# ScalarE's long root block placed behind the first pair's value eviction and LQ copies

### Which function is being tuned?

```python
kk = heads(k * rwkv_k_k)
kk = kk * lax.rsqrt(jnp.maximum(jnp.sum(kk * kk, axis=-1, keepdims=True), 1e-24))
k = k * (1.0 + (a - 1.0) * rwkv_k_a)

def step(S, inp):                       # one token of the recurrence
    r_t, w_t, k_t, v_t, kk_t, a_t = inp
    sa = jnp.einsum('bhvk,bhk->bhv', S, -kk_t)
    S = (S * w_t[:, :, None, :] + sa[..., None] * (kk_t * a_t)[:, :, None, :]
         + v_t[..., None] * k_t[:, :, None, :])
    return S, jnp.einsum('bhvk,bhk->bhv', S, r_t)
```

### What does the change do?

One call of scan_scalar goes two places down. The instructions, their operands and their waits are the same, and no other engine's program changes.

```diff
@@ -2016,9 +2016,9 @@
             grow_scalar(act, 0)
             decay_scalar(act, 0)
             stage_scalar(act, 0)
-            root_scalar(act, 1, 2)
             vtok_scalar(act, 0)
             lq_scalar(act, 0)
+            root_scalar(act, 1, 2)
             key_scalar(act, 1)
             stage_scalar(act, 1)
             y_scalar(act, 0, 0)
```

### What does the profiler show before the change?

One profiled execution on the slowest core, in us unless ns is written; L12 is line 12 of the kernel. 1 busy time (PEld: TensorE's weight loads), 2 busy tenths in 40 slices (PEclk: granted clock), 3 DMA queues, 4 the chain that ended last, 5 costly groups with the idle time before them and its releaser, 6 DMA issues. The chain is left out here.

```text
span 2569.8 us, 48882 instructions
## 1 busy us (share of the span) xinstructions
PE 2457.0 (96%) x18709; PEld 2363.2 (92%) x18709; DVE 1119.5 (44%) x2044; ACT 775.3 (30%) x1587; POOL 1286.3 (50%) x1077
## 2 busy tenths in 40 slices
PE   7999999999999999799989999879999999999997
PEld 6999999999999998588876899769999999999997
DVE  6433333321361574665755552554643333332113
ACT  6443433200120312644336220232433344420002
POOL 2777777655454342133335644005367777765441
PEclk9999999999999999899998999999999999999999
DMA  3433222864132111000122521352143333276411
GB/s 130 159 104 114 99 98 98 277 201 146 46 117 61 45 42 50 2 3 23 40 74 80 183 78 66 120 192 58 42 154 104 105 108 106 98 263 218 147 47 74
DMA packets 282515, 267.99 MB, mean 104 GB/s; under 512 B 13613, under 2 KB 260103, under 8 KB 281488
## 3 DMA queue, kind: packets, MB, share of 16 engines
q1 hardware_dynamic: 226106, 148.56, 19.3%
q10 hardware_dynamic: 56278, 117.60, 12.4%
HBM read 196.04 MB, written 70.07 MB: 104 GB/s over the span
## 5 line engine op out<-in xcount | busy, mean ns | idle before, releaser
L432 POOL TENSOR_TENSOR w_hi<-raw,cst 128x512 fp32r<-128x512 f32 (+2 forms) x222 | 241.4, 1087 | 640.5 <-PE bank L464 489.3
L462 PE MATMUL bank<-chunk_hi,w_lo 128*128 128x344 f32 x1056 | 338.4, 320 | 1.5 <-DVE xa L1270 1.0
L463 PE MATMUL bank<-chunk_lo,w_hi 128*128 128x344 f32 x1056 | 337.5, 320 | 0.0
L464 PE MATMUL bank<-chunk_hi,w_hi 128*128 128x344 f32 x1056 | 337.2, 319 | 0.0
L787 POOL TENSOR_TENSOR slot_lo<-wA,slot_hi 128x512 fp32r<-128x512 f32 x174 | 223.2, 1295 | 165.4 <-ACT slot_hi L782 165.2
L437 POOL TENSOR_TENSOR w_lo<-raw,w_hi 128x512 fp32r<-128x512 f32 (+2 forms) x242 | 275.5, 1139 | 41.2 <-ACT w_hi L429 23.7
L787 POOL TENSOR_TENSOR slot_lo<-wS,slot_hi 128x512 fp32r<-128x512 f32 x168 | 216.9, 1291 | 136.0 <-ACT slot_hi L782 136.0
L462 PE MATMUL bank<-h_hi,w_lo 128*128 128x344 f32 (+1 forms) x744 | 239.8, 322 | 0.0
L464 PE MATMUL bank<-h_hi,w_hi 128*128 128x344 f32 (+1 forms) x744 | 237.6, 319 | 0.0
L463 PE MATMUL bank<-h_lo,w_hi 128*128 128x344 f32 (+1 forms) x744 | 237.4, 319 | 0.0
L886 PE MATMUL bank<-bt_hi,slot_lo 128*128 128x280 f32 x672 | 197.6, 294 | 4.6 <-DVE hl L1190 4.6
(11 more groups left out here) (458 smaller groups left out, 6195.2 us busy)
## 6 DMA issues: line engine op xcount, KB each, us to landing
hid<-hh ACTq DMA_DIRECT2D x44, 516.0 KB, 2.7
hid<-hl ACTq DMA_DIRECT2D x44, 516.0 KB, 3.5
wA<-in_ffn_up SPq DMA_DIRECT2D x88, 256.0 KB, 2.9
wA<-in_ffn_gate SPq DMA_DIRECT2D x86, 256.0 KB, 3.0
chunk_hi<-hid ACTq DMA_DIRECT2D x18, 1032.0 KB, 11.2
chunk_lo<-hid ACTq DMA_DIRECT2D x18, 1032.0 KB, 14.6
raw<-in_ffn_down SPq DMA_DIRECT2D x48, 256.0 KB, 2.8
raw<-in_w_in SPq DMA_DIRECT2D x44, 256.0 KB, 2.8
```

The source lines that it names most:

```text
L432: nc.gpsimd.tensor_tensor(w_hi[part], raw[part], cst[:, C_ONE:C_ONE + 1, 0:ph["width"]].to_broadcast([P, nk, ph["width"]]), ALU.mult)\
L462: nc.tensor.matmul(out, b, hi, start=first, stop=False)
L463: nc.tensor.matmul(out, a, lo, start=False, stop=False)
L464: m = nc.tensor.matmul(out, a, hi, start=False, stop=last)
```

### How fast was the old version?

| what | value |
|---|---|
| time, median of 3 runs (lowest to highest) | 2567.89 us (2567.43 to 2572.41) |
| the profiled execution's own time | 2571.56 us |
| its span in the trace | 2569.8 us |
| TensorE busy over the span | 2457.0 us (96%) |
| ScalarE busy over the span | 775.3 us (30%) |
| VectorE busy over the span | 1119.5 us (44%) |
| TensorE busy from 1053.00 to 1061.00 us, granted clock | 0.76 of 8.00 us, 0.83 |
| TensorE busy from 1061.00 to 1067.00 us, granted clock | 2.79 of 6.00 us, 0.50 |
| TensorE busy from 1076.00 to 1079.00 us, granted clock | 2.30 of 3.00 us, 1.00 |
| TensorE busy from 1079.00 to 1082.00 us, granted clock | 0.00 of 3.00 us, 1.00 |
| TensorE busy from 1082.00 to 1086.00 us, granted clock | 3.58 of 4.00 us, 0.57 |

### What was predicted before the run?

No engine was taken as full where the change acts; a serial round trip between TensorE, ScalarE and VectorE, with ScalarE's program order, bounds it. The sum was 2567.9 + 6.4 + 0.7 = 2575.0 us, range 2571.5 to 2578.0.

### What happened to the run time?

The edit hardly moved the run time (+0.40%).

| what | before | with the change |
|---|---|---|
| time, median of 5 runs each (lowest to highest) | 2567.89 us (2565.47 to 2572.41) | 2578.86 us (2578.07 to 2585.35) |
| the profiled execution's own time | 2571.56 us | 2578.59 us |
| its span | 2569.8 us | 2576.8 us |
| TensorE busy over the span | 2457.0 us | 2457.9 us |
| ScalarE busy over the span | 775.3 us | 776.7 us |

The ratio of the times is 1.0040, with a 95% interval of 1.0028 to 1.0051. The change makes the kernel slower. The busy times hardly move: the same work is done, and the time between its pieces grew.

The account below looks back on a forecast made before the run.

Parts of the forecast that it names:

- The V eviction and the pair products come earlier: Start of the recurrence: the eviction can start at about 1063.85 us, so pair products and LQ copies come about 2.7 us earlier.
- The chain loses 6.4 us net through ScalarE: ScalarE's root block, now behind the LQ copies: first Yl copies come at 1080.4 us instead of 1074.00, 6.4 us lost.
- VectorE and all later levels hang on the first Yl copies: Behind the first Yl copies: the delta product, VectorE's add, pair 1's keys and every later level follow, carrying the 6.4 us.
- The slower clock after the longer idle time costs 0.7 us, by one slow group of products: TensorE's first delta after about 9 us idle: slow by up to 0.8 us, with 0.7 us added.
- The sum starts from 2567.9 us: Base of the forecast: the kernel before at 2567.9 us, to which 6.4 and 0.7 us were added.
- Nothing later gives the delay back: Rest of the span, TensorE 96% busy: little slack to return the loss; the contrary case, slack absorbing it, gave 2566 to 2568 us.

### Why the prediction missed the time, and which of its steps held

Forecast was 2575.0 us, with a range of 2571.5 to 2578.0. Measured were 2578.86 us, 0.9 us above the range, and slower as forecast.

The main cause of the slowdown is the place of ScalarE's 9.1 us root block. Before, the block ran while TensorE and VectorE made and turned the first pair's operands, so 6.4 us of it were hidden. With the change ScalarE stands idle for 6.38 us waiting for those turns, and the block then stands whole in front of pair 1's keys and the Yl copies. Counted from TensorE's first turns, the first Yl copies start at 19.48 us instead of 12.97, 6.51 us later. With the moved block cut from 9.1 to 3.9 us (the roots of all tokens behind pair 1 left out), they started at 13.42 us, and the kernel took 2572.0 us, where the full change took 2577.68 in the same set and the kernel before 2570.9. This shows that the copies wait for the block, not that the change costs the block's whole length: what it costs is the 6.4 us of the block that ScalarE did before while it would have waited anyway.

Point by point:

- *The V eviction and the pair products come earlier.* Right: TensorE's wait for the eviction fell from 3.35 to 0.69 us and the LQ copies came 2.66 us earlier behind the first turns. This gain is given back at once, since the first delta products wait for ScalarE's Yl copies: TensorE idles 9.62 us ahead of them.
- *The chain loses 6.4 us net through ScalarE.* Right: 6.51 us in the first pair of traces. The first Yl copies stood 19.47 to 19.50 us behind the first turns in three executions with the block in its new place, and 12.76 and 12.97 in two with it in the old one. With the V eviction alone put ahead of the block, the loss to the Yl copies was 3.70 us, and the kernel took 2573.14 us against 2570.6.
- *VectorE and all later levels hang on the first Yl copies.* Too narrow. With those copies put ahead of the block as well, the kernel took 2578.5 us, no better. VectorE then waited 9.92 us for pair 1's keys, and TensorE 10.75 us for the second level's copies, which ScalarE also had behind the block.
- *The slower clock after the longer idle time costs 0.7 us, by one slow group of products.* The size held: from the Yl copies to pair 1's turns 18.31 us before and 19.08 after, 0.77 us more, and 21.09 and 21.97 us, 0.88 more, in a second execution of each program. But more than one group was slow: five groups of 32 products, against two before (nine against six in the second executions). The forecast gave no reason why only the first should count, so there was luck in it. The traces give one: from the first level's transposes to the second's VectorE works 5.6 us without waiting, on pair 1's keys among other things, both before and after, and two slow groups of TensorE lie hidden under that. From the third level's start to pair 1's turns the two programs took as long as each other, 10.05 and 10.00 us, and 12.82 and 12.89 us in the second executions. With TensorE's idle time filled by 72 useless turns the first delta products had the full clock, the 0.8 us were gone from the trace, and the kernel took 2576.55 us instead of 2577.68, which is of that size but not clear of the noise.
- *The sum starts from 2567.9 us.* This is the step that failed, as far as is known. The terms added to it, 6.4 + 0.7 = 7.1 us, are what the traces show (7.28 us to pair 1's turns, 7.6 in the second executions). But 2567.9 was the median of three executions, and the profiled one stood at 2571.56. Measured again, the median of 33 executions of the kernel before was 2570.9 us, from 2566.46 to 2577.02. The same sum from there gives 2578.0 us, against 2577.68 measured beside them. In that set the change cost 6.8 us (2577.68 us, ratio 1.0023, 1.0014 to 1.0033), in the first 11.0 us (ratio 1.0040, 1.0028 to 1.0051). The two intervals meet at 1.0028 to 1.0033, which is 7.2 to 8.5 us. The range had 3.0 us above the forecast, less than the base's spread.
- *Nothing later gives the delay back.* Right: the state updates stood 7.8 us later at the recurrence's start and 7.6 at its end, and the attention's weight loads 7.7 later. That the spans differ by 7.0 us, close to the 7.1 forecast, is partly chance: in the second executions the attention's weight loads stood 8.9 us apart and the spans 10.0. From there to the end the kernel before took 922.1 and 917.2 us in its two executions and the changed one 921.4 and 918.3, so single executions of one program differ there by 3 to 5 us.

What stays open: why the first set's medians lay 11.0 us apart and the second's 6.8. In the first set the five executions of the kernel before still had their median at 2567.89 us, and only 7 of the 60 later executions of that kernel lay at or under that, so it is an unlikely draw, and a difference between the sets is not excluded. Part of the spread goes with TensorE's mean granted clock: of the 33 executions, the six at 0.981 or less took 2574.9 us in the median and the thirteen at 0.984 or more 2569.6. The two slowest of the changed kernel, 2583.38 and 2585.35 us, had 0.978, the other three of that set 0.980 and 0.981. What sets this clock in one execution and not in the next was not found. No step beyond the one at the recurrence's start was found in the traces that would belong to the change.

### What carries over to other kernels?

On an engine that works in program order, a long block belongs where the engine would otherwise wait; ahead of moving a short, urgent instruction before it, add up the idle time that the swap opens, as far as the block had filled it, and then look at what stands behind the block. Here products that came 2.7 us earlier were bought with 6.4 us of idle time, and the first copies behind the 9.1 us block came 6.5 us later. And where a forecast's size (7 us) is near the spread of single executions (10.6 us), the base needs more than three of them, or the range must hold that spread.

### What did the runs show of the hardware?

The cost of TensorE's clock around one idle stretch is not a constant of the program. Behind idle times of 9.62 and 9.89 us in two executions of the same kernel, five groups of 32 products in the first and nine in the second took 1.8 to 1.97 us, before they took 1.15 us (in the second, before the work changed). The granted clock from 1082 to 1103 us of the span averaged 0.73 in the one and 0.50 in the other, which is the 1.2 GHz level throughout. The Trainium skill's page "TensorE: Matmul & The Clock Gate" (in its part on the HAM clock gate) says of a kernel's start that the number of matmuls at the lower clock varies between runs of the same kernel; these traces show the like behind an idle stretch in a kernel's middle.

In the one execution that filled the idle stretch on TensorE, the clock did not stay up beyond it. Through the 72 turns in 8.08 us and the 1.83 us of idle time behind them the granted clock was 1.00, and the next group ran in 1.15 us; the four behind it took 1.92 to 1.97 us, with a granted clock of 0.53 from 1083 to 1093 us. Whether products other than turns would have kept it up was not run.

The moved root block pays two table loads of 1.28 us, one ahead of the Ln and one ahead of the Exp, 2.56 of its 9.1 us. The Trainium skill's page "ScalarE: Activation LUTs" (What ACT_TABLE_LOAD costs) has about 1283 ns for a load, which this trace shows, and a drain of some 1380 ns with it, which it doesn't: here the load starts 0.01 us behind the LQ copies' end and the Ln 0.01 us behind the load's end.
